# Convolution stage of a two-block sequence model: pairs of projection tiles by seven block products

### What is the reference?

```python
def branch_inputs(h, w_in, ..., gdn_conv, ..., on_grid):
    z = jnp.matmul(h, w_in).astype(f32)
    aq, ak, av, ag, alr, bq, bk, bv, bg, bbeta, bdec, mg = split_cols(z)
    ...
    qkv = jnp.concatenate([bq, bk, bv], axis=-1)                # 3 x 512 channels
    qkv = jax.nn.silu(conv_grid(qkv, gdn_conv) if on_grid else conv_seq(qkv, gdn_conv))
    bq = l2norm(qkv[..., :512]...) * (128 ** -0.5)
    bk = l2norm(qkv[..., 512:1024]...)
    bv = qkv[..., 1024:]
    ...

def branch_merge(oa, ob, ag, bg, mg, ...):
    ...
    yb = rmsnorm(ob, gdn_onorm) * jax.nn.silu(bg)               # 512 gate channels
    ...
```

### What was edited?

The 512 grid tokens and their 1024 features are taken as four blocks (`be_`, `bf_`, `bg2_`, `bh_`: 512 features x 256 tokens each), and the weights of two tiles as four blocks `a, b, c, d` (512 features x 128 channels each). The 2 x 2 block product is made by seven products in place of eight, with sums of blocks as operands. Each product is four matmuls on 256 tokens. It is used for tile pairs (2,3) to (10,11) and for both pairs of gate tiles; tiles 0 and 1 and the context tokens stay as they were. GpSimd makes the four sums of token blocks once and the four sums of weight blocks for each pair. Products are added up in three banks (X, Y, Z) of a pair, with ScalarE copying a bank's contents between two of them (`g1`, `u2`, `p7`). GpSimd adds these copies to the parts of the convolution's input; for the gate tiles VectorE does. The input has two buffers, of two tiles each. The matmuls for the l2 norms stand after the last convolution pair; they stood after tile 9.

```diff
+    def sum_of_tokens(g, i):
+        o, x, y = ((T1c, bf_, be_), (T2c, bh_, T1c), (T3c, bh_, bf_), (T4c, bg2_, T2c))[i - 1]
+        g.do.tensor_tensor(o, x, y, ALU.subtract).then_inc(sg, ng("cT", i))
+
+    def sums_for_pair(g, p, *only):
...
+        if p >= 2:
+            g.wait_ge(st, nt["cx", p - 2, 3])
+        for i, o, x, y, op in ((3, s3, a, c, ALU.subtract), (1, s1, c, d, ALU.add), (2, s2, s1, a, ALU.subtract), (4, s4_, b, s2, ALU.subtract)):
...
     def ya_g(g):
         meet(g, "gla")
+        sum_of_tokens(g, 3)
         rsq_g(g, s4A, "heads", "a")
+        sums_for_pair(g, 0, 3)
+        for i in (1, 2):
+            sum_of_tokens(g, i)
+        sums_for_pair(g, 0, 1)
+        sums_for_pair(g, 0, 2)
+        sum_of_tokens(g, 4)
+        sums_for_pair(g, 0, 4)
...
+    IN_BANK = {1: "X", 6: "X", 5: "X", 3: "X", 7: "Y", 4: "Y", 2: "Z"}
+    FIRST_IN = (1, 7, 2)
+    GATE_BANKS = {(5, "X"): 2, (5, "Z"): 3, (5, "Y"): 6, (6, "X"): 0, (6, "Z"): 7, (6, "Y"): 5}
+    AFTER_COPY = {6: "g1", 5: "u2", 4: "p7", 3: "x4"}
...
+    def block_product(t, p, what):
...
+        elif what == 3 and p >= GATE_PAIR:
+            t.wait_ge(sv, nv["cx", p, "x4"])
+        else:
+            t.wait_ge(sa, na["cx", p, AFTER_COPY[what]])
+        o = ps["cx", p, IN_BANK[what]]
+        left, right = {1: (a, be_), 2: (b, bg2_), 3: (s4_, bh_), 4: (d, T4c), 5: (s1, T1c), 6: (s2, T2c), 7: (s3, T3c)}[what]
+        for q in range(4):
+            x = mm(t.go, o[:, 0:256], left[:, q, :], right[:, q, :], q == 0 and what in FIRST_IN, q == 3 and what in (2, 3, 4))
...
     def conv_t(t):
-        w, = wviews(4)
-        for m in range(12):
...
-            if m >= 2:
-                p = ps.take(t, "conv", m, 256)
-                projT(t, p, w, 128 * (m % 4), 128, 256, 768, ("conv", m, 256))
-            if m >= 4:
-                p = ps.take(t, "conv", m, 0)
-                projT(t, p, w, 128 * (m % 4), 128, 0, 256, ("conv", m, 0))
...
+        for what in (1, 2, 7, 6, 4, 5):
+            block_product(t, 0, what)
+        block_product(t, 1, 1)
+        block_product(t, 0, 3)
+        nt.mark("weights", 4)
+        for p in range(1, GATE_PAIR):
+            for what in (2, 7, 6, 4, 5) if p == 1 else (1, 2, 7, 6, 4, 5):
+                block_product(t, p, what)
+            context_tile(t, 2 + 2 * p)
+            block_product(t, p, 3)
+            context_tile(t, 3 + 2 * p)
...
+        decay_sums(t, 0)
+        for what in (1, 2, 7, 6, 4, 5):
+            block_product(t, GATE_PAIR, what)
+        block_product(t, GATE_PAIR + 1, 1)
+        block_product(t, GATE_PAIR, 3)
+        for what in (2, 7, 6, 4, 5):
+            block_product(t, GATE_PAIR + 1, what)
+        decay_sums(t, 1)
+        block_product(t, GATE_PAIR + 1, 3)
...
     def conv_a(a):
...
+        def copies(p):
+            m, X = 2 + 2 * p, CIN[p % 2]
+            parts(p)                      # copies product 1 as g1
+            if p:
+                a.wait_ge(sv, nv["conv", m - 3])
+            copied(p, 2, X[:, 0, 256:512], "z")
+            ps.empty(sa, na, "cx", p, "Z")
+            other_parts(p)                # copies p7 and u2
+            copied(p, 4, X[:, 1, 256:512], "y")
+            ps.empty(sa, na, "cx", p, "Y")
+            copied(p, 5, X[:, 1, 512:768], "x4")
+            if p:
+                context_part(p, 0)
+            copied(p, 3, X[:, 0, 512:768], "c12")
+            ps.empty(sa, na, "cx", p, "X")
+            if p:
+                context_part(p, 1)
...
+        from_psum(0)
+        from_psum(1)
+        copies(0)
+        for m in range(2):
+            silu(m)
+        for p in range(GATE_PAIR):
+            middle(p)                     # ScalarE: CO = CI times the middle tap
+            if p + 1 < GATE_PAIR:
+                copies(p + 1)
+                silu(2 + 2 * p)
+                silu(3 + 2 * p)
+        for k in range(len(segs)):        # Ln, then Exp, for the l2 norms
...
+        parts(GATE_PAIR)
+        other_parts(GATE_PAIR)
+        silu(10)
+        silu(11)
+        parts(GATE_PAIR + 1)
+        gate_part(GATE_PAIR)
+        other_parts(GATE_PAIR + 1)
+        gate_part(GATE_PAIR + 1)
...
     def conv_g(g):
...
+        for p in range(GATE_PAIR):
+            sums_for_pair(g, p + 1)
+            whole(p)                      # three sums of 256 elements into the input
+            for m in (2 * p, 2 * p + 1) if p < 4 else ():
+                squares(m)
+        sums_for_pair(g, GATE_PAIR + 1)
```

More of the change, by code:

```diff
@@ L1028, in head_norm_v @@
         v.do.tensor_tensor(sv4, ov.rearrange("p (k d) -> p k d", d=128), s4.unsqueeze(2).to_broadcast([128, 16, 128]), ALU.mult).then_inc(sv, nv())
+    def sum_of_tokens(g, i):
+        o, x, y = ((T1c, bf_, be_), (T2c, bh_, T1c), (T3c, bh_, bf_), (T4c, bg2_, T2c))[i - 1]
+        g.do.tensor_tensor(o, x, y, ALU.subtract).then_inc(sg, ng("cT", i))
+    def sums_for_pair(g, p, *only):
+        w, = weights(g, SLOT_OF[p])
+        a, b, c, d = pair_blocks(w, p)
+        s1, s2, s3, s4_ = SC[p % 2]
+        if p >= 2:
+            g.wait_ge(st, nt["cx", p - 2, 3])
+        for i, o, x, y, op in ((3, s3, a, c, ALU.subtract), (1, s1, c, d, ALU.add), (2, s2, s1, a, ALU.subtract), (4, s4_, b, s2, ALU.subtract)):
+            if not only or i in only:
+                g.do.tensor_tensor(o, x, y, op).then_inc(sg, ng("cS", p, i))
     def gated_v(v, sq, g, of, name):
@@ L1093, in conv_s @@
             load(s, k)
-    def conv_t(t):
-        w, = wviews(4)
-        for m in range(12):
-            if m % 4 == 0 and m:
-                w, = weights(t, 4 + m // 4)
-            if m >= 2:
-                p = ps.take(t, "conv", m, 256)
-                projT(t, p, w, 128 * (m % 4), 128, 256, 768, ("conv", m, 256))
-            if m >= 4:
-                p = ps.take(t, "conv", m, 0)
-                projT(t, p, w, 128 * (m % 4), 128, 0, 256, ("conv", m, 0))
[L1106 to L1119, removed]
+    CI2 = AR[:, 42675:44211].rearrange("p (b n) -> p b n", b=2)
@@ new lines, in program @@
+    CIN = [CI2, CI]
+    T1c, T2c, T3c, T4c = (AR[:, 44211 + 1024 * i:45235 + 1024 * i].rearrange("p (k n) -> p k n", k=4) for i in range(4))
+    SC = [[x[:, 512 * i:512 * i + 512].rearrange("p (k n) -> p k n", k=4) for i in range(4)]
+          for x in (AR[:, 48307:50355], oB.rearrange("p a n -> p (a n)"))]
+    g1c, p7c, u2c = (AR[:, 50355 + 256 * i:50611 + 256 * i] for i in range(3))
+    assert Cv.b <= 42675 and 50355 + 768 <= TOT - 2048
+    be_, bf_, bg2_, bh_ = (hT[:, 4 * (i // 2):4 * (i // 2) + 4, 256 * (i % 2):256 * (i % 2) + 256] for i in range(4))
@@ new lines, in program, with pair_blocks @@
+    SLOT_OF, GATE_PAIR = (4, 5, 5, 6, 6, 7, 7), 5
+    IN_BANK = {1: "X", 6: "X", 5: "X", 3: "X", 7: "Y", 4: "Y", 2: "Z"}
+    FIRST_IN = (1, 7, 2)
+    GATE_BANKS = {(5, "X"): 2, (5, "Z"): 3, (5, "Y"): 6, (6, "X"): 0, (6, "Z"): 7, (6, "Y"): 5}
+    AFTER_COPY = {6: "g1", 5: "u2", 4: "p7", 3: "x4"}
+    LEFT_SUM, RIGHT_SUM = {5: 1, 6: 2, 7: 3, 3: 4}, {5: 1, 6: 2, 7: 3, 4: 4}
+    def pair_blocks(w, p):
+        c = 0 if p % 2 else 256
+        return [w[:, 4 * (i % 2):4 * (i % 2) + 4, c + 128 * (i // 2):c + 128 * (i // 2) + 128] for i in range(4)]
@@ new lines, in block_product @@
+    def block_product(t, p, what):
+        w, = weights(t, SLOT_OF[p])
+        a, b, c, d = pair_blocks(w, p)
+        s1, s2, s3, s4_ = SC[p % 2]
+        if what in LEFT_SUM:
+            t.wait_ge(sg, ng["cS", p, LEFT_SUM[what]])
+        if what in RIGHT_SUM:
+            t.wait_ge(sg, ng["cT", RIGHT_SUM[what]])
+        if what in FIRST_IN:
+            ps.take(t, "cx", p, IN_BANK[what], bank=GATE_BANKS.get((p, IN_BANK[what])))
+        elif what == 3 and p >= GATE_PAIR:
[6 more added lines that the diff above has]
+            x = mm(t.go, o[:, 0:256], left[:, q, :], right[:, q, :], q == 0 and what in FIRST_IN, q == 3 and what in (2, 3, 4))
+        x.then_inc(st, nt("cx", p, what))
@@ new lines, in context_tile @@
+    def context_tile(t, m):
+        w, = weights(t, 4 + m // 4)
+        p = ps.take(t, "conv", m, 0)
+        projT(t, p, w, 128 * (m % 4), 128, 0, 256, ("conv", m, 0))
+    def conv_t(t):
+        for what in (1, 2, 7, 6, 4, 5):
[9 more added lines that the diff above has]
+            context_tile(t, 3 + 2 * p)
+            if p % 2 == 0:
+                nt.mark("weights", SLOT_OF[p])
+        for k in range(len(segs)):
+            t.wait_ge(sg, ng["square", k])
+            w_ = sqs[k].shape[1]
+            p = ps.take(t, "l2", k)
+            mm(t.go, p[:, 0:w_], ones, sqs[k], True, True).then_inc(st, nt("l2", k))
+        decay_sums(t, 0)
[7 more added lines that the diff above has]
+        block_product(t, GATE_PAIR + 1, 3)
@@ L1123, in decay_sums @@
     def decay_sums(t, c):
-        p = ps["gam",] if c else ps.take(t, "gam")
+        p = ps["gam",] if c else ps.take(t, "gam", bank=1)
         pv = p[:, 0:144].rearrange("p (q n a h c) -> p q n a h c", q=3, n=2, a=6, h=2)
@@ L1139, in from_psum @@
```

(81 more changed lines are left out.)

### What does the profiler show before the change?

One profiled execution on the slowest core, in us unless ns is written; L12 is line 12 of the kernel. 1 busy time (PEld: TensorE's weight loads), 2 busy tenths in 40 slices (PEclk: granted clock), 3 DMA queues, 4 the chain that ended last, 5 costly groups with the idle time before them and its releaser, 6 DMA issues.

```text
span 1312.3 us, 25037 instructions
## 1 busy us (share of the span) xinstructions
PE 1264.8 (96%) x10163; PEld 806.9 (61%) x10163; DVE 701.4 (53%) x1434; ACT 419.3 (32%) x916; POOL 397.8 (30%) x470
## 2 busy tenths in 40 slices
PE   5999999999999999999999999998999999999897
PEld 3454655555656667687445885776645786776553
DVE  4356567847234444573473564455646383355745
ACT  4243213254433332101024012454613112354621
POOL 0100000202334443182432220333761250233671
PEclk9999999999999999999999999999999999999999
DMA  9710112011230200042326215011004415010001
GB/s 310 287 64 0 67 66 80 23 42 65 67 129 3 67 3 3 2 150 108 142 79 137 97 32 193 1 65 35 20 16 99 135 32 193 1 65 1 1 1 64
DMA packets 71537, 96.62 MB, mean 74 GB/s; under 512 B 27639, under 2 KB 35247, under 8 KB 71422
## 3 DMA queue, kind: packets, MB, share of 16 engines
q1 hardware_dynamic: 71050, 94.76, 21.7%
q10 hardware_dynamic: 372, 0.27, 0.1%
HBM read 92.89 MB, written 2.13 MB: 72 GB/s over the span
## 4 chain that ended last, share of the span: by engine, by line
PE 86%; DVE 5%; SPq 3%; ACT 2%; DMA 1%; issue 1%; POOL 0%; DVEq 0%; POOLq 0%; ACTq 0%
PE PS L147 82%; PE PS L2846 3%; DVE AR L2952 1%; SPq L187 1%; DMA bias_rows<-AR 1%; DMA AR<-in_final_g 1%; ACT AR L3074 1%; SPq L304 1%; SPq L308 1%; SPq L309 0%; SPq L312 0%; DVE AR L2939 0%; DVE AR L866 0%; PE PS L2164 0%; PE PS L1425 0%
## 5 line engine op out<-in xcount | busy, mean ns | idle before, releaser
L147 PE MATMUL PS<-AR 64*64 64x64 f32 (+12 forms) x9526 | 1197.4, 323 | 19.4 <-DVE AR L2952 6.2
L147 PEld LDWEIGHTS PS<-AR 64*64 64x64 f32 (+5 forms) x9526 | 737.1, 152 | 454.1 <-issue 350.3
L3074 ACT ACTIVATE AR<-AR 128x257 f32<-128x257 f32 (+5 forms) x160 | 84.9, 530 | 109.8 <-DVE AR L2952 101.0
L2952 DVE CUSTOM_DVE_ANT_0 AR<-PS,AR 128x257 f32<-128x257 f32 (+5 forms) x160 | 72.3, 452 | 59.4 <-PE PS L147 42.8
L412 POOL TENSOR_TENSOR AR<-AR 128x1 f32<-128x1 f32 (+4 forms) x26 | 21.9, 841 | 258.6 <-DVE AR L407 211.8
L1189 DVE SCALAR_TENSOR_TENSOR AR<-AR 128x441 f32<-128x441 f32 (+2 forms) x96 | 78.6, 819 | 15.7 <-ACT AR L1146 12.0
L3135 POOL TENSOR_SCALAR AR<-AR 128x257 f32<-128x257 f32 (+5 forms) x96 | 53.4, 556 | 81.0 <-DVE AR L2958 75.5
L1612 DVE TENSOR_TENSOR AR<-PS,AR 128x256 f32<-128x256 f32 x60 | 25.5, 425 | 85.7 <-PE PS L147 82.3
L3133 POOL TENSOR_SCALAR AR<-AR 128x128 f32<-128x128 f32 (+3 forms) x64 | 39.0, 609 | 65.6 <-DVE AR L2958 61.7
L2053 POOL TENSOR_TENSOR AR<-AR 128x512 f32<-128x512 f32 x36 | 49.4, 1372 | 28.8 <-DMA AR<-in_w_o 25.8
L2846 PE MATMUL PS<-AR 128*128 128x128 f32 x352 | 48.9, 276 | 8.7 <-DVE AR L2939 3.8
(11 more groups left out here) (264 smaller groups left out, 966.6 us busy)
## 6 DMA issues: line engine op xcount, KB each, us to landing
AR<-in_w_in SPq DMA_DIRECT2D x16, 2048.0 KB, 8.9
AR<-in_w_mod SPq DMA_DIRECT2D x6, 2048.0 KB, 13.0
AR<-in_w_out SPq DMA_DIRECT2D x4, 2048.0 KB, 12.6
AR<-in_x SPq DMA_DIRECT2D x8, 512.0 KB, 5.6
AR<-in_w_in SPq DMA_DIRECT2D x4, 1024.0 KB, 7.3
AR<-in_w_o SPq DMA_DIRECT2D x2, 2048.0 KB, 8.1
AR<-in_w_in SPq DMA_DIRECT2D x2, 1664.0 KB, 8.7
AR<-in_w_in SPq DMA_DIRECT2D x12, 256.0 KB, 4.2
```

The costliest lines, as they stand in the source:

```text
L147: return t.matmul(o, l, r, start=s, stop=p, skip_group_check=True)
L2952: v.do.tensor_tensor_reduce(PB[j % NJP][e][:, 0:nk], ps["s", l, j, e][:, 0:nk], bias_for(qb, kind, 2 * a + e, nk), 1.0, 3e38, ALU.add, ALU ...
L3074: a_.do.activation(P, P, ACT.Exp, bias=mn[:, j % NJS, e:e + 1], scale=-1.0, accum_out=su[:, j % NJS, e:e + 1]).then_inc(sa, na("p", l, j, e))
```

### How fast was the old version?

| | before |
|---|---|
| time, median of 3 runs | 1313.24 us (1312.98 to 1313.71) |
| the profiled execution's own time | 1314.08 us |
| its span in the trace | 1312.3 us |
| PE busy in the span | 1264.8 us (96%) |
| DVE busy | 701.4 us (53%) |
| ACT busy | 419.3 us (32%) |
| POOL busy | 397.8 us (30%) |
| granted TensorE clock, mean | 0.997 of full speed |

### What did the forecast say?

The prediction took TensorE's chain of matmuls to bound this stage. Its saving of 11.7 us less 7.4 us of added waits and tail left 4.3 us, giving 1309.0 us, between 1303.0 and 1316.0 us.

### What happened to the run time?

New time over old: 1.0174, so slower.

| | before | changed |
|---|---|---|
| median time | 1313.11 us (4 runs beside the changed kernel's) | 1336.2 us (4 runs, 1334.72 to 1338.2) |
| ratio | | 1.0174, 95% interval 1.0161 to 1.0186 |
| span of the profiled execution | 1312.3 us | 1333.6 us |
| first matmul of the next stage starts at | 339.40 us | 359.79 us |
| DVE busy | 701.4 us | 727.9 us |

The kernel became 23 us slower. Of the 21.3 us by which the span grew, 20.4 lie ahead of the next stage's first matmul. What was one unbroken run of matmuls in the earlier trace rows has gaps now. The first view is the timeline of TensorE after the change (start us, us, engine, line, operation, shapes, count, and in brackets the idle time in front and what ended it). L1055 are the transposes ahead of the stage, L1219 is ScalarE's copy of a product, L1297 is the Ln of the l2 norms.

The account below looks back on a forecast made before the run.

Parts of the forecast that it names:

- what TensorE saves: Matmuls of seven pairs of tiles: seven products take 11.7 us where a pair took 13.3 us, saving 11.7 us in all.
- the tap loop: VectorE's work on a pair of tiles: about 19 us, near balance with TensorE's 18.5 us with the context tiles.
- the head of the stage: Sums ahead of the stage share time with VectorE's head norm: 2 us lost.
- the wait behind twelve Exp: At the first gate pair, a product waits for a copy that stands behind twelve Exp: 2 us lost.
- The wait at pair 1: At pair 1, the sixth product waits for a copy behind tiles 0 and 1: 3 us lost.
- full clock before and after: TensorE's matmuls of the seven pairs: the 11.7 us saving was taken at full clock in both kernels.
- The named way to the other side: Contention costs VectorE 8 us a pair; five pairs run at 22 us on the taps; about 1319 us; slower 0.14.
- the forecast's own 7.4 us: Added time subtracted from the 11.7 us saved: head norm 2, pair 1 3, first gate pair 2, tail 0.4 us.
- the tail: The end of the stage gets 0.4 us longer.

### Why was the prediction wrong?

**The outcome and its main cause.** Forecast were 1309.0 us, 4 us faster; the kernel took 1336.2 us, 23 us slower. The main cause is the sums that GpSimd makes for the seven products: they slow VectorE while they run, and ScalarE and TensorE wait for it. With the 24 weight sums of the loop left out, the kernel took 1321.7 us, 14.5 us less. With the eight sums ahead of the stage left out, it took 1330.3 us, 5.9 us less. Placing the copies and four products of the first gate pair ahead of the twelve Ln and Exp gave 6.5 us, at 1329.7 us. All three gave 26.7 us, at 1309.5 us, so they account for the whole loss between them. (The kernels without these sums take other blocks as operands in the same number of matmuls, and their output isn't the reference's.)

**Right: what TensorE saves.** The forecast took 11.7 us for seven pairs, from 417 and 208 ns a pass. A pair of tiles with its context tiles took 20.7 us before and 19.03 us with the block products, in the kernel with all three edits, where TensorE didn't wait: 11.6 us for seven. The passes were a little longer than the forecast read them: a tile's 16 passes of 512 and 16 of 256 columns took 10.35 us, which gives an estimate of 431 and 216 ns. Both were read too low alike, so the saving came out right, but TensorE's time for a pair was 19.0 us and not 18.5.

**Wrong: the tap loop was held to be in balance with TensorE, the failed step.** The forecast gave VectorE's loop over a pair of tiles about 19 us: 12.9 us of taps, 4 to 5 us of contention with GpSimd, and 1.7 us of Silu and middle tap. It called this near balance with TensorE's 18.5 us, and its sum has no term for the loop. The 24 weight sums of the loop alone cost 14.5 us. A pair measured 21.6 us from first tap to first tap, the next two 21.3 and 24.0 (in the last of them GpSimd's sums for the gate pair fell beside the second tile too), and TensorE needed 19.0. Of the 21.6 us, taps without contention were 13.7 us (5.83 and 1.01 us a tile, twice), contention 5.8 us, Silu and middle tap with the gaps 2.1 us. Each of the three terms was a little short. A loop that lies above the bound costs in every pair, where a little below costs nothing.

Of the 5.8 us, 4.7 lie in the tile beside GpSimd's four sums and three sums into the input, within the 4 to 5 us forecast. The rest is GpSimd's squares on two context taps, which the estimate left out. GpSimd's seven sums took 9.3 us a pair (6.14 and 3.11), where 6.5 was forecast. The price of one sum can be read from single instructions of the kernel before. Here is one tap, of 0.69 us when alone, and the one square of GpSimd beside it:

```profile
213.49 1.54 DVE L1189 SCALAR_TENSOR_TENSOR AR<-AR 128x448 f32<-128x448 f32 x1
213.51 1.04 POOL L1209 TENSOR_TENSOR AR<-AR 128x512 f32<-128x512 f32 x1 [17.87 <-DVE AR L1189]
```

Beside a row of 512-element sums in the changed kernel a tap takes 1.5 to 1.7 us, most often near 1.6, and such a sum takes 1.5 us in the mean, against 1.27 us where VectorE does nothing. One tap goes with one sum, so the two engines take turns, and each sum costs VectorE about 0.9 us.

The Trainium skill has this in "SBUF — State Buffer", section "Who interferes with whom": a VectorE instruction with two SBUF inputs contends with a GpSimd instruction that reads SBUF, and the ports that the two share are an exclusive lock. The trace agrees: a tap of 0.69 us grew by about 0.9 us beside each sum, and VectorE's products with both operands in SBUF grew from 0.69 to 2.18 us in the mean while GpSimd made its sums.

**Wrong: the head of the stage.** The forecast allowed 2 us for the sums beside the head norm. VectorE's four gating products took 8.8 us in place of 2.9, TensorE waited 5.0 us, and its transposes then ran at half clock (3.68 us, 1.91 without the gap). Without these sums 5.9 us came back.

**Wrong: the first gate pair.** The forecast allowed 2 us for the wait behind twelve Exp. TensorE waited 5.4 us for Ln and 5.0 us for the copy. Ln and Exp with two table loads ran from 317.9 to 336.0 us on ScalarE, 18 us in one piece, behind the late middle taps and ahead of a copy that TensorE needed. The wait at pair 1, forecast at 3 us, was 3.6.

**Missing: the clock.** The forecast took full clock before and after. In or after TensorE's waits of 3.6 to 5.4 us the granted clock fell from 2.4 to 1.2 GHz in four periods, and this cost about 8 us. The changed kernel's waits of 1.9 and 2.0 us had no such fall behind them; two waits of that length in other kernels had. The Trainium skill's page "TensorE: Matmul & The Clock Gate", section "HAM oscillation — how this bites in real kernels", describes this: idle gaps between bursts of matmuls bring the half clock back, and the next burst starts at it. The trace agrees, with 6 passes in 2 us behind such gaps against 11 at full clock.

**The named way to the other side** was more contention, 8 us a pair, with a loop of 22 us and 1319 us in all. It named the right mechanism. The contention was below 8 us, but the loop took 21.3 to 24.0 us all the same. The sum to 1319 us also left out the forecast's own 7.4 us for the head, pair 1, the first gate pair and the tail. The rest of the way to 1336 us is that these cost more than forecast, and the clock.

**A belief that fell afterwards.** I held that slower taps cost time only because a product now waits for a copy in ScalarE's order. The kernel before with 24 unused sums beside its taps took 1322.6 us, 9.2 us slower. Its taps grew from 0.82 to 1.02 us, and TensorE waited 6.8 us for the first Ln. So of the 14.5 us that these sums cost in the changed kernel, about 9 were there in the old order too. What makes up the other 5 was not separated: the order, the banks, the places of the sums, or the shorter time that TensorE needs for a pair.

**Open.** Even with none of the operand sums and the better place for the copies, the kernel is only 0.36% faster than before (interval 0.23 to 0.48), where 11.6 us would be 0.88%. Of that gap 4.0 us are two waits for copies, about 1.7 us clock, and some 1.5 us weren't found. Whether another engine or another time for the sums would keep the gain wasn't tried.

### What carries over to other kernels?

Before you give work to an idle GpSimd, look at what VectorE does at the same moment: here each 512-element sum took about 0.9 us from it, although VectorE was busy for only half of the span. An engine with slack in the average may set the pace of a stage; compare its loop with the bound's loop stage by stage, and treat a forecast "near balance" as a loss. Price every wait that you expect on TensorE with the half clock that may follow it, and look for long blocks of one in-order engine (here 18 us of Ln and Exp) that stand ahead of a copy on which TensorE waits.

### What did the runs show of the hardware?

- VectorE instructions with two SBUF operands and GpSimd's elementwise instructions took turns, one tap to one sum: about 1.58 us a tap where 0.69 us is its own. VectorE's 512-element products went from 0.69 to 2.18 us in the mean beside GpSimd's sums.
- The contention hits both: GpSimd's first sum of 1024 elements took 4.47 us beside a 2.29 us product of VectorE, where the last of these sums took 2.36 us with VectorE idle. That product, which had started 0.04 us before the sum, took its usual 2.29 us.
- The clock fell to 1.2 GHz in or after every wait of TensorE of 3.0 to 6.8 us in this stage, in all kernels timed here. After waits of 1.9 to 2.1 us it fell in some places (a mean of 0.83 from 220 to 230 us with all three edits, about the wait of 2.05 us; 0.50 from 274 to 276 us in the kernel with the gate copies moved, behind a wait of 1.89 us) and stayed at 1.00 in others (the two such waits of the changed kernel, for example).
